# The first super-block's mixer in a loop of its own, with the items of all four engines in another order

## The chip, the cores and the metric

One Trainium2 chip, all 8 of its cores, each with one of the 8 prompt sequences and 16 of the 128 decoding sequences. No core talks to another. The metric is the device time of the slowest core in microseconds (us); the profile shows one execution on the slowest core (core 3).

## What is computed

One layer of a hybrid decoder. The part that the change touches is the Mamba-2 mixer: a projection of the normed input, a causal convolution of width 4, and the chunked state-space sum in chunks of 128 tokens.

```python
def _ssd(x, dt, A, Bm, Cm, h0):
    ...
    a_cs = jnp.cumsum(dt * A, axis=2)
    ...
    decay = jnp.exp(jnp.where(causal[:, :, None, None], diff, -jnp.inf))
    cb = jnp.einsum('bcqgn,bcsgn->bcqsg', Cm, Bm).astype(jnp.float32)
    w_in = cb[..., None] * decay * dt[:, :, None]
    y_diag = jnp.einsum('bcqsgr,bcsgrp->bcqgrp', w_in, x)
    ...
    st = jnp.einsum('bcsgn,bcsgrp->bcgrpn', Bm, xw).astype(jnp.float32)
    ...
    y_off = jnp.einsum('bcqgn,cbgrpn->bcqgrp', Cm, h_prev) * jnp.exp(a_cs)[..., None]
```

Then y gets `d_skip * x`, is gated by `silu(z)`, normed within each of 8 groups, and goes through `w_ssd_out`. Beside it a pooling mixer runs over `v` (windows 2, 4, 8, 16, each with a 256x256 matrix of its own, `w_pool_group`). Both are merged by sigmoid gates. Ahead of the mixer and behind it lies a SwiGLU FFN.

## The kernel before, in words

A core's 2176 tokens are done in two super-blocks: `SBS[0]` with 1024 prompt tokens, `SBS[1]` with 1024 prompt tokens and the 128 decoding tokens. Each runs through FFN 1, mixer, pooling and merge, FFN 2 and the embedding gate. Within the mixer the work is cut into 16 units, one per group (8) and half of 512 tokens (2); `Unit.i` runs from 0 to 15. Weights come in slabs into six slots of SBUF (and a seventh small one for `pg`); `load` (L1673) on GpSimd's queue waits until the slot's last reader is done, then issues.

Every engine runs its own program, written out by hand in order: `pe_program`, `act_program`, `dve_program`, `pool_program`, `sp_program`. An instruction waits for the events named ahead of it. PSUM has 8 banks; `take` (L344) gives the next bank of a ring and waits until what was in it has been read. In the first mixer the projections and three of the four convolution tiles turn in the ring `k.dense` (banks 0 to 2), all else in `k.narrow` (banks 3 to 7).

What a unit needs, in the order of the data:

- TensorE projects six tiles of 128 channels, 8 matmuls of 512 columns each (`proj`, items 0 to 3 for x, B and C, 4 and 5 for z). ScalarE copies 0 to 3 into `pre16` (`pre`, L904) and takes Silu of 4 and 5 (`silu_z`, L1005).
- GpSimd puts the last three columns of the unit before in front (`tails`), TensorE convolves (`conv`, 64 matmuls of 32x32), ScalarE takes Silu with the bias (`silu_x`, L1026).
- TensorE turns x and B to tokens and multiplies C with B (`turn`, L491, L497), ScalarE copies the first two (`to_tokens`, L909, L912), VectorE weighs x (`weigh`, L1381), TensorE forms the chunk states (`states`), VectorE chains the four chunks (`states`, L1422), ScalarE copies them to bf16 (`state_out`, `state_out2`, L961, L966).
- GpSimd prepares the four decay arguments (`lbm`, L1746), TensorE spreads the cumulated decay (`decay`), VectorE adds (L1365), ScalarE takes Exp (`decay_w`, L950), VectorE multiplies with C·B (`w_out`, L1398), TensorE sums inside the chunk (`y_sum`) and from the state before it (`y_before`).
- VectorE puts y together in two halves (`y_inside` L1306, `y_out` L1317, `y_add` L1324), GpSimd gates it (`gate_y`, L1754), ScalarE squares (`square`, L978), TensorE sums the squares (`group_norm`), ScalarE takes the root (`group_rs`, L986, L988), VectorE writes y (`group_norm`, L1351).

The four `mixer` loops (L622, L1052, L1503, L1791) go over one index i and issue, in step i, the items of unit i (`un`), of unit i-1 (`u1`) and of unit i-2 (`u2`), as `around` gives them; the same loop serves both super-blocks. Ahead of the units stands the chain that makes dt and its cumulated sum, once for each half of 512 tokens: `dt_sum` on TensorE, `dt_one` on ScalarE (L858 to L863), `dt_one` on VectorE (L1261 to L1289), `dt_two` on ScalarE, `dt_turn` on TensorE (L432 and 32 small matmuls), `dt_two` on VectorE (L1294). In the first mixer TensorE issues `dt_turn` of the first half behind all six projections of unit 0.

At the end, TensorE does `pool_v` for gi 3 (at i 16), gi 2 (at i 17) and, behind the mixer, gi 1: 4 tiles of 8 matmuls each. Then `pool_g(sb, 3)` reads the slab `pg`, and `merge_a` the slabs `gab` 0 and `so` 0. VectorE does `pool_stage(sb, 3)`, two scans and a difference (L1469, L1472). GpSimd loads `v` at i 14 and, at i 16, these three, in five DMAs of 512 KB:

```python
            if i == 14:
                load(s, ('v', 1)); load(s, ('v', 0))
            if i == 16:
                load(s, ('so', 0)); load(s, ('gab', 0))
            if i == (18 if s else 16):
                ...
                load(s, ('pg',))
```

Of the kernel before, what the change touches and what calls it, by code (L numbers as in the profile page):

```python
# [9 lines left out]
ALU = mybir.AluOpType  # L10
# [352 lines left out]
def pe_program(k, e):  # L363
# [119 lines left out]
    def turn(un):  # L483
# [8 lines left out]
        i.then_inc(mm_done.up(('x_tm', u)), 1)  # L492
        p = k.take(pe, ('B_tm', u), k.narrow)
# [4 lines left out]
        i.then_inc(mm_done.up(('B_tm', u)), 1)  # L498
        p = k.take(pe, ('CB', u), k.narrow)
# [42 lines left out]
    def states(un):  # L542
        u = un.u
        pe.wait_ge(act_done, ('B_tm', u))
        pe.wait_ge(dve_done, ('xw', u))
        for c0 in (0, 2):
            p = k.take(pe, ('dS', u, c0), k.narrow)
            for c in (c0, c0 + 1):
                i = mm(p[:, (c - c0) * 256:(c - c0 + 1) * 256], k.B_tm[:, c, :], k.xw[:, c, :])
            i.then_inc(mm_done.up(('dS', u, c0)), 1)  # L550

    def y_sum(un):
        u = un.u
        xc = k.xc[un.i % 2]
# [9 lines left out]
    def y_before(un):  # L564
        u = un.u
        xc = k.xc[un.i % 2]
        for pr in range(2):
            p = k.take(pe, ('yo', u, pr), k.narrow)
            pe.wait_ge(act_done, ('ST16', u))
            for c in range(4):  # L570
                cs = slice(c * 128, (c + 1) * 128)
                i = mm(p[:, cs], k.ST16[:, c, pr * 128:(pr + 1) * 128], xc[:, 3, cs])
            i.then_inc(mm_done.up(('yo', u, pr)), 1)
# [10 lines left out]
    def y_state(un, q):  # L584
# [8 lines left out]
        i.then_inc(mm_done.up(('yo', un.g, q), ('y', u)), 1)  # L593
        pe.wait_ge(pool_done, ('Bm', un.g, q))
# [27 lines left out]
    def mixer(sb):  # L622
        units = sb.units
        last_t = len(sb.ts) - 1
        k.dense, k.narrow = (0, 1, 2), (3, 4, 5, 6) if sb.s else (3, 4, 5, 6, 7)
        pe.wait_ge(k.const_in, 'all')
        pe.wait_ge(k.constb_in, 'all')
        dt_sum(sb, sb.parts[0])
        norm(sb, 'mix', last_t, k.narrow)
        for i in range(len(units) + 2 + sb.s):  # L630
            un, u1, u2, s0, s1, s2, s3 = around(units, i)
            if i == 2 and sb.s:
                dt_turn(sb, sb.parts[2])
            if u2:
                y_before(u2)
            if s2:
                y_sum_s(s2)
            if u1 and sb.s:
                decay_pair(u1, (0, 1))
            if un:  # L640
                proj(un, (0, 1))
            if s0:
                proj(s0, (0, 1))
            if s1:
                decay_s(s1)
            if u1:
                turn(u1)
            if s1:
                turn_s(s1)
            if un:  # L650
                proj(un, (2, 3))
            if s0:
                proj(s0, (2, 3))
            if i == 1:
                dt_turn(sb, sb.parts[1])
            if i == 1 and sb.s:
                dt_sum(sb, sb.parts[2])
            if u1:
                states(u1)
            if i == 17 and sb.first:  # L660
                pool_v(sb, 2, k.dense)
            if i == 17 and sb.s:
                pool_v(sb, 3, k.dense, (0,))
            if i == 18:
                pool_v(sb, 3, k.narrow, (1,))
            if s1:
                y_state(s1, 0)
            if s2:
                y_state(s2, 2)
            if u2:  # L670
                group_norm(u2, k.narrow)
            if s3:
                group_norm(s3, k.narrow if i < 18 else (7,))
            if un:
                proj(un, (4, 5))
            if s0:
                proj(s0, (4, 5))
            if un and i:
                decay(un, (0, 1))
            if i == 0:  # L680
                dt_sum(sb, sb.parts[1])
                dt_turn(sb, sb.parts[0])
            if un and i:
                decay(un, (2, 3))
            if s1:
                y_state(s1, 1)
            if s2:
                y_state(s2, 3)
            if un:
                conv(un)  # L690
            if s0:
                conv_s(s0)
            if u1:
                y_sum(u1)
            if i == 0:
                decay(un, (0, 1, 2, 3))
            if i == 16 and sb.first:
                pool_v(sb, 3, k.dense)

# [111 lines left out]
def act_program(k, e):  # L811
# [94 lines left out]
    def to_tokens(un):  # L906
        u, nch = un.u, un.nch
        act.wait_ge(mm_done, ('x_tm', u))
        e.copy(k.x_tm[:, :, :, :], k.of(('x_tm', u))[:, :].bitcast(BF16)[:, 0:1024].rearrange("p (c e d) -> p c e d", c=8, e=2)).then_inc(  # L909
            act_done.up(('x_tm', u)), 1)  # L910
        act.wait_ge(mm_done, ('B_tm', u))
        e.copy(k.B_tm[:, :, :], k.of(('B_tm', u))[:, :].bitcast(BF16)[:, 0:512].rearrange("p (c d) -> p c d", c=4)).then_inc(  # L912
            act_done.up(('B_tm', u), ('out', ('B_tm', u))), 1)

# [1263 lines left out]
```

## Time and profile before

| what | value |
|---|---|
| median of 3 runs | 2357.83 us (2356.18 to 2578.79) |
| the profiled execution | 2357.53 us |
| its span on the slowest core, first to last instruction | 2355.9 us |
| spans of the eight cores | 2344.0 to 2355.9 us |
| granted TensorE clock, mean of each core | 0.971 to 0.975 |
| busy in the span: TensorE, VectorE, ScalarE, GpSimd | 92%, 45%, 40%, 26% |

Durations below come from the profiled execution. PE is TensorE, PEld its weight load, DVE VectorE, ACT ScalarE, POOL GpSimd, SP SyncE. A row of the timeline merges neighbours of one line: start, duration from the first start to the last end, engine, line, operation, tiles, shape, count, and in brackets the idle time before it and who ended it. All matmuls are issued from line 368, so they are told apart by tiles and shapes.

### The profile page before, as it was taken

The numbers are of one execution on the slowest core, as the hardware profiler recorded it, in microseconds if no ns is written. First come the engines' busy times: TensorE is split into PE (matmuls) and PEld (weight loads), VectorE is DVE, ScalarE is ACT, GpSimd is POOL, SyncE is SP. The second block draws the span as 40 slices with busy tenths as digits, with TensorE's granted clock in tenths as the row PEclk, the third lists the DMA queues.
The fourth block names the chain that finished last, engine by engine and source line by source line (L and its number), as shares of the span: only waits on it lengthen the run. The fifth ranks groups of instructions, "written<-read, shape, count | busy, mean of one in ns | idle before, by whom it ended". The sixth has DMA issues, their size and how long they took to land.

```text
span 2355.9 us, 41548 instructions; the slowest of 8 cores (2344.0 to 2355.9 us)
## 1 busy us (share of the span) xinstructions
PE 2164.9 (92%) x15058; PEld 1078.4 (46%) x15058; DVE 1071.4 (45%) x2060; ACT 947.3 (40%) x1699; POOL 602.8 (26%) x637
## 2 busy tenths in 40 slices
PE   6999889998999999989999878887878999999996
PEld 2444444444444444434554444444444555455543
DVE  2111478888523311263221476777778323422134
ACT  3110479896211211262110467776773311311124
POOL 2000135454100000031000246766672100000003
PEclk9999899999999999999999989999989999999998
DMA  9745535347774437279445416766668674333422
GB/s 156 104 57 75 121 47 87 68 82 105 97 143 74 75 54 108 45 170 197 63 68 76 126 34 151 160 149 152 145 148 166 98 141 74 60 61 51 73 45 81
DMA packets 217879, 234.93 MB, mean 100 GB/s; under 512 B 18224, under 2 KB 179984, under 8 KB 217552
## 3 DMA queue, kind: packets, MB, share of 16 engines
q0 software_dynamic: 174112, 139.78, 42.3%
q1 hardware_dynamic: 43568, 92.48, 12.5%
q8 instruction: 126, 2.06, 0.3%
q14 instruction: 73, 0.60, 0.1%
HBM read 331.73 MB, written 40.28 MB: 158 GB/s over the span
## 4 chain that ended last, share of the span: by engine, by line
PE 75%; DVE 11%; issue 6%; ACT 5%; POOL 1%; DMA 1%; SPq 1%; DVEq 0%; ACTq 0%; POOLq 0%
PE bank L368 74%; DVE sb_arena L1422 2%; DVE sb_arena L1398 2%; DVE sb_xn L1230 1%; ACT sb_arena L1026 1%; DVE sb_arena L1351 1%; DMA sb_arena<-xT 1%; DVE sb_arena L1433 1%; DVE sb_arena L1230 1%; ACT sb_arena L822 1%; DVE sb_S L1422 1%; ACT sb_arena L909 1%; PE bank L491 1%; ACT sb_arena L904 1%; SPq L1945 1%
## 5 line engine op out<-in xcount | busy, mean ns | idle before, releaser
L368 PE MATMUL bank<-sb_xn,sb_wsl 128*128 128x512 bf16 (+1 forms) x5232 | 1023.0, 351 | 31.5 <-DVE sb_arena L1433 17.7
L368 PEld LDWEIGHTS bank<-sb_xn,sb_wsl 128*128 128x128 bf16 x5232 | 472.4, 99 | 538.8 <-issue 68.9
L368 PE MATMUL bank<-sb_arena 128*128 128x512 bf16 (+5 forms) x2888 | 407.4, 290 | 73.5 <-DVE sb_arena L1433 13.2
L368 PE MATMUL bank<-sb_arena,sb_wsl 128*128 128x512 bf16 (+1 forms) x2096 | 405.9, 349 | 1.1 <-DVE sb_arena L1616 0.9
L1240 DVE TENSOR_TENSOR sb_arena<-bank,sb_arena 128x512 bf16<-128x512 f32 (+1 forms) x220 | 134.3, 612 | 480.5 <-PE bank L368 479.9
L843 ACT ACTIVATE sb_arena<-bank 128x512 f32<-128x512 f32 (+1 forms) x220 | 116.8, 533 | 506.6 <-PE bank L368 475.4
L368 PEld LDWEIGHTS bank<-sb_arena 128*128 128x128 bf16 (+2 forms) x2888 | 205.5, 102 | 250.5 <-issue 107.3
L368 PEld LDWEIGHTS bank<-sb_arena,sb_wsl 128*128 128x128 bf16 x2096 | 190.5, 99 | 200.5 <-issue 3.6
L368 PE MATMUL bank<-sb_xn,sb_arena 128*128 128x512 bf16 (+1 forms) x1168 | 226.2, 350 | 1.9 <-DVE sb_xn L1230 1.8
L822 ACT ACTIVATE sb_arena<-sb_arena 128x512 bf16<-128x512 f32 (+1 forms) x200 | 100.2, 556 | 290.7 <-DVE sb_arena L1252 222.2
L1252 DVE SCALAR_TENSOR_TENSOR sb_arena<-bank,sb_arena 128x512 f32<-128x512 f32 (+1 forms) x80 | 48.9, 611 | 244.7 <-PE bank L368 244.7
L368 PEld LDWEIGHTS bank<-sb_xn,sb_arena 128*128 128x128 bf16 x1168 | 105.5, 99 | 115.3 <-issue 8.8
L1746 POOL TENSOR_TENSOR sb_arena<-sb_farp,sb_arena 128x512 f32<-128x512 f32 x128 | 129.9, 1043 | 49.2 <-DVE sb_arena L1294 49.2
L1563 DVE SCALAR_TENSOR_TENSOR sb_arena<-sb_arena,bank 128x512 f32<-128x512 f32 (+1 forms) x80 | 48.5, 607 | 196.0 <-PE bank L368 196.0
L1754 POOL TENSOR_TENSOR sb_arena<-sb_arena 128x512 f32<-128x512 f32 x64 | 91.4, 1447 | 172.7 <-DVE sb_arena L1324 172.7
L1139 ACT ACTIVATE sb_arena<-bank 128x512 f32<-128x512 f32 (+1 forms) x80 | 42.7, 534 | 230.4 <-PE bank L368 225.0
L368 PE MATMUL bank<-sb_arena,sb_one 128*128 128x512 bf16 (+1 forms) x280 | 77.3, 365 | 37.0 <-ACT sb_arena L822 27.4
L1680 POOL DMA_DIRECT2D sb_wsl<-w_gu x30 | 26.4, 883 | 313.3 <-PE bank L368 312.7
L1230 DVE SCALAR_TENSOR_TENSOR sb_xn<-sb_arena,sb_vec 128x512 bf16<-128x512 f32 (+1 forms) x120 | 75.0, 696 | 68.8 <-ACT sb_arena L830 68.8
L1365 DVE TENSOR_TENSOR sb_arena<-bank,sb_arena 128x512 f32<-128x512 f32 x128 | 79.7, 683 | 47.8 <-PE bank L368 47.3
L1026 ACT ACTIVATE sb_arena<-bank,sb_vec 128x512 bf16<-128x512 f32 x128 | 77.4, 688 | 52.3 <-PE bank L368 52.3
L1680 POOL DMA_DIRECT2D sb_wsl<-w_in x52 | 46.3, 897 | 177.3 <-PE bank L368 177.3
(158 smaller groups left out, 1949.0 us busy)
## 6 DMA issues: line engine op xcount, KB each, us to landing
sb_wsl<-w_gu POOLq DMA_DIRECT2D x25, 1024.0 KB, 15.9
sb_wsl<-w_in POOLq DMA_DIRECT2D x20, 1024.0 KB, 13.7
sb_wsl<-w_in POOLq DMA_DIRECT2D x32, 512.0 KB, 15.4
sb_arena<-ssm SPq DMA_DIRECT2D x32, 512.0 KB, 5.2
o_ssm_s<-sb_arena SPq DMA_DIRECT2D x32, 512.0 KB, 4.2
sb_arena<-w_gu POOLq DMA_DIRECT2D x13, 1024.0 KB, 13.9
sb_wsl<-w_d POOLq DMA_DIRECT2D x9, 1024.0 KB, 12.5
hscr<-sb_arena SPq DMA_DIRECT2D x4, 2048.0 KB, 8.1
```

The costliest lines, as they stand in the source:

```text
L368: return e.matmul(out, l, r, start=start, stop=stop)
L822: e.activation(k.sq[:, j, 0:n], src[:, j, lo:lo + n], AF.Square).then_inc(act_done.up(('sq', s, nm, t, j)), 1)
L843: e.activation(k.tmpA[len(silus) % 2][:, 0:n], k.of(('gate',) + name)[:, 0:n], AF.Silu).then_inc(act_done.up(('silu',) + name, ('out', ('g ...
L1026: e.activation(xc[:, j, 0:n], k.of(('conv', u, j))[:, 0:n], AF.Silu, bias=k.vec[:, VC['conv_b'] + un.idx[j]:VC['conv_b'] + un.idx[j] + 1]) ...
L1230: e.scalar_tensor_tensor(dst[:, j, lo:lo + n], src[:, j, lo:lo + n], vcol(nm, j), k.rs[:, 0:n], ALU.mult, ALU.mult).then_inc(dve_done.up(( ...
L1240: e.tensor_tensor(k.hid[:, jt + q, lo:lo + n], k.of(('up',) + name)[:, 0:n], k.tmpA[turn_of(k, name) % 2][:, 0:n], ALU.mult).then_inc(dve_ ...
L1252: e.scalar_tensor_tensor(hm, k.of(name)[:, 0:n], 0.5, hm, ALU.mult, ALU.add).then_inc(dve_done.up(('hd', s, f, ct * 4 + m, t), ('out', nam ...
L1365: e.tensor_tensor(k.lbm[:, r, 0:n], k.of(('dec', u, r))[:, 0:n], k.lbm[:, r, 0:n], ALU.add).then_inc(dve_done.up(('arg', u, r), ('out', (' ...
L1422: e.scalar_tensor_tensor(dst[:, cols], src[:, cols], cd[:, 4 * g + r, un.part.c0 + c:un.part.c0 + c + 1], dS[:, c % 2 * 256 + r * 64:c % 2 ...
L1680: e.dma_start(out=k.wsl[n][:, k0:k0 + nk, at0:at0 + ncol], in_=k.dram[t][r0:r0 + nk * 128, c0:c0 + ncol].rearrange("(kc p) n -> p kc n", p ...
L1746: e.tensor_tensor(k.lbm[:, r, 0:n].rearrange("p (c q) -> p c q", c=nch), k.farp[:, :].unsqueeze(1).to_broadcast([128, nch, 128]), k.tm[:, ...
L1754: e.tensor_tensor(k.y2[:, j, 0:n], k.y2[:, j, 0:n], k.sz[un.i % 2][:, j, 0:n], ALU.mult).then_inc(pool_done.up(('y2', u, j)), 1)
```

## The change

`around` is replaced by `near`, which gives the units i+1 (`nx`), i, i-1, i-2 and i-3. Helpers that did two or four parts in a row take the part as an argument (`turn` becomes `turn_x`, `turn_b`, `turn_cb`; `to_tokens` becomes `tokens_x`, `tokens_b`; `states`, `y_before`, `decay_w`, `square`, `silu_z`, `silu_x`, `y_inside`, `y_out`, `y_add`, `group_norm`, `decay`, `w_out`, `lbm`, `gate_y` take an index). `y_add` now waits for its own half alone:

```diff
-    def y_add(un):
+    def y_add(un, j):
         u, n = un.u, un.n
-        dve.wait_ge(dve_done, ('yd', u, 1))
-        dve.wait_ge(dve_done, ('yoe', u, 1))
-        for j in range(2):
-            e.tensor_tensor(k.y2[:, j, 0:n], k.y2[:, j, 0:n], k.yoe[:, j, 0:n], ALU.add).then_inc(dve_done.up(('ye', u, j)), 1)
+        dve.wait_ge(dve_done, ('yd', u, j))
+        dve.wait_ge(dve_done, ('yoe', u, j))
+        e.tensor_tensor(k.y2[:, j, 0:n], k.y2[:, j, 0:n], k.yoe[:, j, 0:n], ALU.add).then_inc(dve_done.up(('ye', u, j)), 1)
```

`tokens_x` and `tokens_b` also wait until the last unit's readers of `x_tm` and `B_tm` are done, `y_sum` for `x_tm`, `y_before` for block 3 of the Silu. Each engine's mixer gets a loop for the first super-block, and an `else` with the old order for the second. The four new loops, TensorE's first:

```diff
+        if sb.first:
+            for i in range(-1, len(units) + 2):
+                nx, un, u1, u2, u3 = near(units, i)
+                if un:
+                    proj(un, (1,))
+                if i == 1:
+                    dt_turn(sb, sb.parts[1])
+                if u1:
+                    states(u1, 0)
+                if u2:
+                    group_norm(u2, k.narrow)
+                if un:
+                    proj(un, (4,))
+                if i == -1:
+                    dt_turn(sb, sb.parts[0])
+                if un:
+                    proj(un, (5,))
+                if i == 0:
+                    decay(un, (0, 1, 2, 3))
+                if un and un.i:
+                    decay(un, (1,))
+                if u1:
+                    states(u1, 2)
+                    y_sum(u1)
+                if i == 16 and sb.first:
+                    pool_v(sb, 3, k.dense)
+                if un:
+                    conv(un)
+                if u1:
+                    y_before(u1, 0)
+                    y_before(u1, 1)
+                if nx:
+                    proj(nx, (0,))
+                if un and un.i:
+                    decay(un, (3,))
+                if un:
+                    turn_x(un)
+                    turn_b(un)
+                if un and un.i:
+                    decay(un, (2,))
+                if nx:
+                    proj(nx, (3,))
+                if i == -1:
+                    dt_sum(sb, sb.parts[1])
+                if nx:
+                    proj(nx, (2,))
+                if un:
+                    turn_cb(un)
+                if i == 16 and sb.first:
+                    pool_v(sb, 2, k.dense)
+                if nx and nx.i:
+                    decay(nx, (0,))
```

ScalarE:

```diff
+        if sb.first:
+            for i in range(-2, len(units) + 3):
+                nx, un, u1, u2, u3 = near(units, i)
+                if u1:
+                    decay_w(u1, 0)
+                if un:
+                    pre(un, (0,))
+                if u1:
+                    tokens_x(u1)
+                if i == 1:
+                    dt_two(sb, sb.parts[1])
+                if i == -2:
+                    dt_two(sb, sb.parts[0])
+                if u1:
+                    decay_w(u1, 2)
+                    decay_w(u1, 3)
+                    decay_w(u1, 1)
+                if i == 17 and sb.first:
+                    pool_v(sb, 3)
+                if u1:
+                    tokens_b(u1)
+                if u2:
+                    square(u2, 0)
+                if un:
+                    pre(un, (3,))
+                if i == 1:
+                    dt_three(sb, sb.parts[1])
+                if i == -1:
+                    dt_three(sb, sb.parts[0])
+                if u2:
+                    square(u2, 1)
+                if i == 0:
+                    dt_one(sb, sb.parts[1])
+                if un:
+                    pre(un, (1,))
+                    pre(un, (2,))
+                if i == 17 and sb.first:
+                    pool_v(sb, 2)
+                if u2:
+                    group_rs(u2)
+                if un:
+                    silu_z(un, 0)
+                    silu_z(un, 1)
+                if u1:
+                    state_out(u1)
+                    state_out2(u1)
+                if un:
+                    silu_x(un, 0)
+                    silu_x(un, 2)
+                    silu_x(un, 3)
+                    silu_x(un, 1)
```

VectorE:

```diff
+        if sb.first:
+            for i in range(0, len(units) + 3):
+                nx, un, u1, u2, u3 = near(units, i)
+                if u2:
+                    states(u2, (3,))
+                    y_inside(u2, 0)
+                    y_inside(u2, 1)
+                    y_out(u2, 0)
+                    y_add(u2, 0)
+                if i == 0:
+                    dt_two(sb, sb.parts[0])
+                if u1:
+                    decay(u1, (3,))
+                    decay(u1, (2,))
+                if u2:
+                    y_out(u2, 1)
+                if i == 1:
+                    dt_one(sb, sb.parts[1])
+                if u2:
+                    y_add(u2, 1)
+                if u1:
+                    weigh(u1)
+                    w_out(u1, (0,))
+                    w_out(u1, (1,))
+                if i == 1:
+                    dt_two(sb, sb.parts[1])
+                if u1:
+                    w_out(u1, (2,))
+                    w_out(u1, (3,))
+                if un:
+                    decay(un, (0,))
+                if i == 17 and sb.first:
+                    pool_stage(sb, 3)
+                if u1:
+                    states(u1, (0, 1))
+                if u2:
+                    group_norm(u2, (0,))
+                    group_norm(u2, (1,))
+                if u1:
+                    states(u1, (2,))
+                if un:
+                    decay(un, (1,))
```

GpSimd:

```diff
+        if sb.first:
+            for i in range(0, len(units) + 6):
+                nx, un, u1, u2, u3 = near(units, i)
+                if i == 15 and s == 0:
+                    pool_tails(sb, 3)
+                if un and un.i:
+                    tails(un)
+                if un and un.p == 0 and un.g >= 1 and un.g < 7:
+                    load(s, ('cv', un.g + 1)); load(s, ('z', un.g + 1))
+                if i == (22 if s else 20):
+                    if s:
+                        pool.wait_ge(mm_done, ('dS', (1, 7, 2), 3, 2))
+                        pool.wait_ge(dve_done, ('y2', (1, 7, 2)))
+                    load(s, ('pg',))
+                if un and un.p == 0 and un.i:
+                    diag(sb, un.g)
+                if i == 15:
+                    load(s, ('v', 1)); load(s, ('v', 0))
+                if i == 16 and s == 0:
+                    pool.wait_ge(mm_done, ('conv', (0, 7, 1), 3))
+                    e.tensor_copy(k.tail16[:, 7, :, :], k.pre16[:, :, 512:515]).then_inc(pool_done.up(('tailsave', (0, 7, 1))), 1)
+                if u2:
+                    gate_y(u2, 0)
+                if i == 17 and s == 0:
+                    pool_tails(sb, 2)
+                if u2:
+                    gate_y(u2, 1)
+                if un:
+                    lbm(un, (0, 1))
+                    lbm(un, (2, 3))
+                if i == 19:
+                    load(s, ('so', 0)); load(s, ('gab', 0))
```

## Rows read from the trace of the kernel before

**Rows 1.** Busy time by stretch: us, then busy us (count) of each engine, PEclk, DMA share

```profile
348.00:548.00 200.00, 191.56 (x1976) 98.68 (x1983) 173.96 (x408) 182.08 (x293) 101.70 (x110) 1.00 0.48 83
```

**Rows 2.** What TensorE waited for, 240 to 600 us: total, times, longest

```profile
PE bank L368 <- DVE sb_arena L1381: 8.0, 13, 4.2
PE bank L368 <- DVE sb_S L1422: 4.6, 14, 0.4
PE bank L368 <- ACT sb_arena L859: 4.6, 1, 4.6
...
PE bank L368 <- issue: 2.9, 1, 2.9
```

**Rows 3.** Timeline of TensorE, one unit

```profile
433.39 1.13 PE L368 MATMUL bank<-sb_arena,sb_DGs 32*32 32x512 bf16 x64
434.46 1.27 PE L368 MATMUL bank<-sb_arena 128*64 128x128 bf16 x24
435.57 3.62 PE L368 MATMUL bank<-sb_xn,sb_wsl 128*128 128x512 bf16 x16
...
443.91 0.60 PE L368 MATMUL bank<-sb_arena 128*128 128x256 bf16 x4 [0.38 <-DVE sb_arena L1381]
...
449.73 1.13 PE L368 MATMUL bank<-sb_arena,sb_DGs 32*32 32x512 bf16 x64
```

**Rows 4.** Timeline of the other engines in the same unit

```profile
432.72 2.48 DVE L1365 TENSOR_TENSOR sb_arena<-bank,sb_arena 128x512 f32<-128x512 f32 x4
...
434.65 2.42 ACT L1026 ACTIVATE sb_arena<-bank,sb_vec 128x512 bf16<-128x512 f32 x4 [1.22 <-PE bank L368]
...
437.08 1.28 ACT L950 ACT_TABLE_LOAD   x1
...
440.25 2.81 POOL L1754 TENSOR_TENSOR sb_arena<-sb_arena 128x512 f32<-128x512 f32 x2 [5.36 <-DVE sb_arena L1324]
...
442.54 1.23 DVE L1381 TENSOR_TENSOR sb_arena<-bank,sb_arena 128x1024 bf16<-128x1024 bf16 x1 [1.84 <-ACT sb_arena L909]
...
448.37 0.85 DVE L1422 SCALAR_TENSOR_TENSOR sb_S<-sb_arena,bank 128x64 f32<-128x64 f32 x4
```

**Rows 5.** Timeline of the mixer's start

```profile
268.36 10.52 PE L368 MATMUL bank<-sb_xn,sb_wsl 128*128 128x512 bf16 x48
...
280.36 0.68 DVE L1289 TENSOR_TENSOR sb_arena<-sb_arena 96x512 f32<-96x512 f32 x1
...
297.31 2.85 PE L368 MATMUL bank<-sb_xn,sb_wsl 128*128 128x512 bf16 x8
...
298.79 0.69 DVE L1261 TENSOR_TENSOR sb_arena<-sb_arena 96x512 f32<-96x512 f32 x1
...
306.45 0.68 DVE L1289 TENSOR_TENSOR sb_arena<-sb_arena 96x512 f32<-96x512 f32 x1
...
314.90 1.13 PE L368 MATMUL bank<-sb_arena,sb_DGs 32*32 32x512 bf16 x64 [0.42 <-DVE sb_S L1422]
```

**Rows 6.** Timeline of the mixer's end

```profile
547.91 1.13 PE L368 MATMUL bank<-sb_arena,sb_DGs 32*32 32x512 bf16 x64
...
557.60 1.82 POOL L1680 DMA_DIRECT2D sb_wsl<-w_so  x2
...
561.14 0.91 POOL L1680 DMA_DIRECT2D sb_arena<-w_pg  x1
...
571.00 4.76 POOL L1754 TENSOR_TENSOR sb_arena<-sb_arena 128x512 f32<-128x512 f32 x2 [8.94 <-DVE sb_arena L1324]
...
584.74 1.89 PE L368 MATMUL bank<-sb_arena 128*128 128x512 bf16 x8
```

**Rows 7.** DMA issued between 561.1 and 562 us: size, us to landing

```profile
sb_arena<-w_pg POOLq DMA_DIRECT2D x1, 512.0 KB, 17.1
```

**Rows 8.** Busy time by stretch, columns as in rows 1

```profile
296.00:300.00 4.00, 3.92 (x11) 1.53 (x12) 2.99 (x5) 3.01 (x4) 0.00 (x0) 0.59 0.02 4
...
563.00:570.00 7.00, 7.00 (x40) 3.44 (x39) 3.78 (x6) 2.34 (x4) 0.00 (x0) 1.00 1.26 148
```

More of the change, by code:

```diff
@@ L540, in decay_s, with states @@
         i.then_inc(mm_done.up(('epm', u)), 1)
-    def states(un):
+    def states(un, c0):
         u = un.u
@@ L562, in y_sum, with y_before @@
             i.then_inc(mm_done.up(('y', u, pr)), 1)
-    def y_before(un):
+    def y_before(un, pr):
         u = un.u
         xc = k.xc[un.i % 2]
[L567 to L573, printed above, removed]
+        p = k.take(pe, ('yo', u, pr), k.narrow)
+        pe.wait_ge(act_done, ('ST16', u))
+        pe.wait_ge(act_done, ('xc', u, 3))
+        for c in range(4):
+            cs = slice(c * 128, (c + 1) * 128)
+            i = mm(p[:, cs], k.ST16[:, c, pr * 128:(pr + 1) * 128], xc[:, 3, cs])
+        i.then_inc(mm_done.up(('yo', u, pr)), 1)
     def y_sum_s(un):
@@ L629, in mixer @@
         norm(sb, 'mix', last_t, k.narrow)
[L630 to L698, printed above, removed]
@@ L945, in decay_w @@
             return
-        for r in range(4):
-            act.wait_ge(dve_done, ('arg', u, r))
-            if un.i:
-                act.wait_ge(mm_done, ('y', un.sb.units[un.i - 1].u, 1))
-            e.activation(k.W[:, r, 0:n], k.lbm[:, r, 0:n], AF.Exp).then_inc(act_done.up(('dec', u, r)), 1)
+        act.wait_ge(dve_done, ('arg', u, r))
+        if un.i:
+            act.wait_ge(mm_done, ('y', un.sb.units[un.i - 1].u, 1))
+        e.activation(k.W[:, r, 0:n], k.lbm[:, r, 0:n], AF.Exp).then_inc(act_done.up(('dec', u, r)), 1)
     def state_out(un):
@@ L1208, in last_unit, with near @@
     return sb.units[-1].smp.u if sb.s else sb.units[-1].u
-def around(units, i):
-    u = [units[i - d] if 0 <= i - d < len(units) else None for d in range(4)]
-    return u[:3] + [x.smp if x else None for x in u]
+def near(units, i):
+    return [units[i - d] if 0 <= i - d < len(units) else None for d in range(-1, 4)]
 def dve_program(k, e):
@@ L1361, in decay @@
             return
-        for r in range(4):
+        for r in rs:
             dve.wait_ge(mm_done, ('dec', u, r))
@@ L1408, in states @@
             dve.wait_ge(pool_done, 'S zero')
-        for c in range(4):
+        for c in cs:
             src = k.S[:, g, :] if c == 0 else k.Sv[:, c - 1, :]
@@ L1742, in lbm @@
             return
-        for r in range(4):
+        for r in rs:
             if un.i:
```

536 lines of the change are left out of this document (322 added, 214 removed).

## The prediction

> **What bounds the kernel now.** I read the busy time per stretch first, then what TensorE waited for, then one unit of the first mixer instruction by instruction, then the two ends of that mixer. In its steady part (348 to 548 us) TensorE is busy 191.6 of 200 us, ScalarE 182.1, VectorE 174.0 [rows 1]: three engines within 10% of each other, TensorE first. What it waits for there is short and repeats: VectorE's weighed x (L1381) and its last chunk state (sb_S, L1422, 4.6 us in 14 times); besides that there is a single stall of 4.6 us at the mixer's start (ACT L859) and one of 2.9 us put down to "issue", which no instruction explains [rows 2].
>
> One unit, from convolution to convolution, takes 449.73 - 433.39 = 16.34 us [rows 3]. By starts, TensorE's work in it is: convolution 1.07, the inside and the before products (24 matmuls) 1.11, three pairs of projections of 3.45 each, and some 2.6 for transposes, C·B, states, norm and decays. The waits are the 0.38 in brackets ahead of the states and the 0.33 of sb_S [rows 2, 3], each with 0.17 more since a matmul's shown end outlasts the start spacing, and 0.14 ahead of the convolution: 1.2 us. So TensorE alone needs 15.15 us a unit, and that is the floor of any order.
>
> **The change, part by part.** The helper splits add no matmul, activation or vector operation; all items of a unit remain, and so do the two table loads per unit of ScalarE (Exp/Ln, then Silu). The second mixer issues as before, except that the add of y (L1324) waits per half; that can save VectorE a release (0.14, below) between the second product and the first add, in each of 16 units. It is late there only in part of them: I take -0.5 us (0 to -2).
>
> *Steady part.* In the new order TensorE, after the convolution, has y_before of the unit before (8 of the 24 matmuls, 0.43) and then the next unit's projection 0, in the bank that convolution block 0 leaves; the first Silu must be out. Silu starts 434.65 - 433.39 = 1.26 after the convolution's start and the first of the four, which overlap to 2.42 in all, is out 0.69 later [rows 4], and a release costs 0.14 (weigh ends at 442.54 + 1.23 = 443.77, the states start at 443.91): projection 0 starts at 1.26 + 0.69 + 0.14 = 2.09, where TensorE is free at 1.07 + 0.43 = 1.50. That is a new wait of 0.59. A second chain ends at nearly the same place: states part 2 is issued 0.9 before the convolution, VectorE starts on it 0.52 later (0.39 for two matmuls of 256 columns to end, 0.13 for the release), then does states 2 (0.85), decay 1 (2.48 / 4 = 0.62) and states 3 (0.85), 2.2 in all with the overlap of neighbours [rows 4], and y_before's second bank waits for that: 0.14 + 0.52 + 2.2 + 0.22 for the half itself = 3.1 against 0.90 + 2.09 = 2.99, so 0.1 more. The transposes of x then start 1.94 later and find all four Silus done (2.42). On ScalarE the path from the Silus through table load (1.28 [rows 4]), four Exps, four copies and two squares (5.5 by the start spacings of the same operations today) to the norm's matmul is 1.26 + 2.42 + 6.8 + 0.14 = 10.65 after the convolution's start, and TensorE comes there at 10.7 by itself: no wait, but only 0.1 of slack. Its other old waits go: weigh now has 1.5 us of room, and S is not on the path. New unit: 15.15 + 0.59 + 0.1 = 15.8 us, 0.53 less than 16.34. Between the convolutions of unit 1 (314.90) and unit 15 (547.91) lie 14 units [rows 5, 6]: -7.4 us. Bounds: at the floor of 15.15 it is -16.7; above, no gain if ScalarE's 182.1 / 200 x 16.34 = 14.9 us of work a unit gets two more waits of 0.7, so -17 to +1.
>
> *Start of the mixer.* Now TensorE covers the chain that makes dt of part 0 with 48 projection matmuls (268.36 to 278.8) [rows 5]. In the new order dt_turn of part 0 stands ahead of all projections, and its input is ready when VectorE ends L1289, at 281.04 [rows 5]. TensorE stands from 268.4 to 281.1, 12.7 us, and then runs on the low clock for a while: behind the 4.6 us stall of today eight matmuls at 297.31 took 2.85 us, where sixteen take 3.62 [rows 3, 5]. By the spacings above I reach convolution 0 at 297.2, some 8 us later. But convolution 1 hangs on the dt chain of part 1 on VectorE, which starts at 298.79 now, behind the decays of unit 0, and ends at 307.1 (306.45 + 0.68). In the new order it starts behind four decays at about 299.1 and ends at 307.5; then turn of dt at 308.1, states, projections 4 and 5, y_sum: convolution 1 at 314.4 to 315.2, against 314.90. So the 8 us fall into cover for a wait that was there: 0 us, from -1 (y_sum 0 is then already done) to +4 (a longer low clock delays the decays, and with them the chain).
>
> *End of the mixer.* GpSimd issues the loads of so 0, gab 0 and then pg. Now this is at 557.60 to 562.05, behind the gating of unit 14 [rows 6], 8.6 us after the end of the last convolution (548.97). In the new loop they are at i == 19 and 20: behind both gatings of unit 15. I count from the end of the last convolution. TensorE: states of unit 15 at 7.7, norm 8.6, y_sum done 10.7, pool_v 3 (four tiles of 8 matmuls, 6.9, and 0.6 for the low clock) to 18.2, then y_before of unit 15. VectorE multiplies and adds its two halves by 21.4. GpSimd then gates the second half, beside VectorE's scans. Alone one half takes 1.4 us; today's two took 4.76 instead of 2.81 [rows 4, 6]. So the second takes 1.4 to 3.3, and the first load is issued at 23.1 to 25.0; I take 24.1. From the first issue to the landing of pg, the last of five loads, it is now 561.14 + 17.1 - 557.60 = 20.6 us [rows 6, 7], in which the DMA engines are full (share 1.26) [rows 8], so issuing them together elsewhere takes the same. pg lands at 44.7. Who waits: pool_g 3 on TensorE, now at 584.74 - 548.97 = 35.8, just behind pool_v 1. Everything else ahead of it would be done by 35.5 (pool_v 2 waits 2.3 us for ScalarE, whose copies stand behind unit 15's squares). So TensorE idles 9 us and starts 8.9 later than today. Behind such a wait it runs at the lower of its two levels, 1.2 GHz: from 296 to 300 us the granted clock was 0.59 on the mean, of which the 0.50 of the low level lasted 3.3 us [rows 8], half of it lost: 1.6. Together +10.5; bounds: +6 (gate at its quickest, landing 2 us sooner, no low clock to speak of) to +14. The stage behind it is TensorE's own, so nothing gives this back.
>
> What the row shows of the gate beside the scan is 4.76 us for two halves [rows 6]. The Trainium skill (SBUF — State Buffer, Who interferes with whom) has a VectorE instruction with two SBUF inputs contend with a GpSimd one that reads SBUF, as an exclusive lock: the loser waits for the whole instruction. By that rule the second gate would wait out one scan and the first issue would come at the late end, 25.0 or later, which makes the sum 0.9 us larger; by the quick row it is 1.0 smaller.
>
> **Sum.** The profiled execution took 2357.5 us (span 2355.9 and 1.6 around it), 0.3 under the median of the runs. 2357.5 + 0 (start) - 7.4 (14 units) + 10.5 (end) - 0.5 (second mixer) = 2360.1 us: the gain of the loop is spent on a load that comes late.
>
> **Rivals.** (a) pg does not bind: the five loads land before TensorE has done pool_v 1, for instance as two of them overlap better with no other traffic. Then the end gains about 0.3 instead of losing 10.5 and the time is 2349. Against it: the engines are full today in the same 17 us with nothing else on them; for it: only that landing and issue are known from one place. (b) The loop reaches the floor because Silu's bank wait falls into a gap I count twice: 14 x 1.2 = -16.7, with the end +10.5: 2351. For it: 0.59 is one single wait of small terms; against it: 0.1 us of slack on ScalarE. (c) Slower: the loop gains nothing or loses. Place: ScalarE between the last Silu and the second square, L978. It has 14.9 of work in 15.8 and now stands in the circle convolution - Silu - table load - Exp - square - norm - projections 4, 5 - convolution. If gating of half 1 ends later than my 8.8 after the convolution by over 1.1 us (the row with 3.3 a half shows that it can beside other VectorE work), square, norm and all behind slip: each further 0.5 us gives 14 x 0.5 = 7. It decides from 1.1 us on; at 1.6 us more the time is 2367, at 2.1 it is 2374. (d) The change doesn't do what it says for the path: waits only move, the unit stays at 16.34: 2367.5.
>
> **Chances.** Forecast (loop gains 3 to 11, pg late by 6 to 14) 0.55; (a) 0.14; (b) 0.1; (c) 0.1; (d) 0.08; other 0.03. The forecast's own range is 2354 to 2367. The range for 8 in 10 goes from (a) with a good loop to (c) and (d) with the late gate: 2346 to 2372. A measurement of this kernel tells about 2% (47 us) from no change; none of the cases comes near it, as it would take 3 us a unit. Faster by over 2%: 0.01; within: 0.96; slower by over 2%: 0.03.
>
> **What would show it.** Right: starts of convolutions 15.7 to 15.9 us apart; TensorE's waits in the loop on the Silu of block 0 (today's ACT L1026) of some 0.4 each, none on the weighing; TensorE idle from 268.4 to about 281; convolution 1 at 315 within 1; issue of so 0 some 24 us behind the last convolution and an unexplained TensorE wait of 8 to 10 us ahead of pool_g 3, with the clock down to half behind it. Wrong: a unit over 16.2 us or under 15.4; convolution 1 later than 319; pool_g 3 starting right behind pool_v 1.

## The result and the profile after

The changed kernel takes 0.54% longer: ratio 1.0054, 95% interval 1.0036 to 1.0072, no difference by the bound of 2%. Its profiled execution took 2367.99 us (span 2366.1, on core 6) beside 2357.5 (span 2355.9, on core 3) before. The median over all its executions, 2460.92 us, holds some in which the cores of a die ran at a lower clock; neither a ratio nor anything below rests on those, and e2 has only two others, too few for a ratio. The forecast was 2360 in a range of 2346 to 2372.

Waits of TensorE on the slowest core, 240 to 600 us (engine and line, what it waited for: total us, times, longest), answering to [rows 2]:

```profile
PE bank L368 <- DMA sb_arena<-w_pg: 13.6, 1, 13.6
PE bank L432 <- DVE sb_arena L1424: 12.7, 1, 12.7
PE bank L368 <- DVE sb_S L1554: 6.1, 14, 0.8
PE bank L368 <- issue: 2.1, 2, 1.9
```

Two long waits are new: on dt at the start (DVE L1424, which ends the chain that makes dt), and on pg at the end. The waits on weigh are gone, as forecast; those on the states (L1554) remain. The timeline of the start, TensorE, answers to [rows 5]:

```profile
281.70 1.03 PE L432 MATMUL bank<-sb_ident_f,sb_arena 32*128 32x32 f32 x8 [12.66 <-DVE sb_arena L1424]
...
298.03 1.13 PE L368 MATMUL bank<-sb_arena,sb_DGs 32*32 32x512 bf16 x64
...
315.39 1.13 PE L368 MATMUL bank<-sb_arena,sb_DGs 32*32 32x512 bf16 x64
```

Convolution 0 comes 9.0 us later than before (298.03 against 288.99), convolution 1 only 0.5 later (315.39 against 314.90). In the mean over the cores it is 9.9 and 1.3 us: most of the 12.66 us of idle fell into cover. One unit, all engines, answers to [rows 3, 4]:

```profile
410.83 0.95 PE L368 MATMUL bank<-sb_arena 128*128 128x256 bf16 x18
...
411.39 0.85 DVE L1554 SCALAR_TENSOR_TENSOR sb_arena<-sb_arena,bank 128x64 f32<-128x64 f32 x4 [0.62 <-PE bank L368]
...
411.71 1.14 PE L368 MATMUL bank<-sb_arena,sb_DGs 32*32 32x512 bf16 x64
...
412.33 0.83 ACT L1046 CAST sb_arena<-sb_arena 128x768 bf16<-128x768 f32 x1 [0.50 <-DVE sb_arena L1554]
412.76 0.84 DVE L1554 SCALAR_TENSOR_TENSOR sb_S<-sb_arena,bank 128x64 f32<-128x64 f32 x4
...
413.31 0.83 PE L368 MATMUL bank<-sb_arena 128*128 128x128 bf16 x8 [0.46 <-DVE sb_S L1554]
...
414.22 1.67 PE L368 MATMUL bank<-sb_xn,sb_wsl 128*128 128x512 bf16 x7
...
427.74 1.13 PE L368 MATMUL bank<-sb_arena,sb_DGs 32*32 32x512 bf16 x64
```

The unit is 427.74 - 411.71 = 16.03 us. TensorE waits 0.46 ahead of y_before (the eight matmuls of 128 columns at 413.31). Its first half starts 0.15 behind ScalarE's copy of states 1 to 3 (412.33 + 0.83 = 413.16), its second behind VectorE's states 3 (ends 413.60). A row "x7" of a projection has one record missing. In the ninth unit stands a stall that the profile puts down to "issue", with the clock low behind it (four matmuls in 1.88 us):

```profile
432.85 1.88 PE L368 MATMUL bank<-sb_xn,sb_wsl 128*128 128x512 bf16 x4 [1.90 <-issue]
```

The end, GpSimd and TensorE, answers to [rows 6]:

```profile
543.13 1.13 PE L368 MATMUL bank<-sb_arena,sb_DGs 32*32 32x512 bf16 x64
...
566.47 1.27 POOL L1938 TENSOR_TENSOR sb_arena<-sb_arena 128x512 f32<-128x512 f32 x1 [0.69 <-ACT sb_arena L1057]
567.67 1.81 POOL L1865 DMA_DIRECT2D sb_wsl<-w_so  x2
...
571.21 0.91 POOL L1865 DMA_DIRECT2D sb_arena<-w_pg  x1
571.23 7.07 PE L368 MATMUL bank<-sb_xn,sb_wsl 128*128 128x512 bf16 x31
...
579.57 0.88 POOL L1865 DMA_DIRECT2D sb_wsl<-w_po  x1 [0.43 <-issue]
...
591.87 3.57 PE L368 MATMUL bank<-sb_arena 128*128 128x512 bf16 x8 [13.57 <-DMA sb_arena<-w_pg]
595.24 2.63 PE L368 MATMUL bank<-sb_xn,sb_wsl 128*128 128x512 bf16 x8
```

The first load goes out 567.67 - 543.13 - 1.06 = 23.5 us behind the last convolution's end, where it was 8.6. TensorE has done pool_v 1 at 578.3 and stands until pg is there, 20.4 us behind its own issue (17.1 before [rows 7]):

```profile
sb_arena<-w_pg POOLq DMA_DIRECT2D x1, 512.0 KB, 20.4
```

Busy time by stretch (us, busy us and count of each engine, granted clock, DMA share, GB/s), as [rows 8]: the engines are full, and the clock is at its lower level, 1.2 GHz, until TensorE has run a while again. Eight matmuls took 3.57 and the next eight 2.63 us where 1.89 is usual, 2.4 us in all.

```profile
576.00:581.00 5.00, 2.30 (x11) 0.86 (x9) 4.51 (x9) 1.97 (x4) 1.21 (x3) 1.00 1.17 128
...
586.00:592.00 6.00, 0.13 (x1) 0.13 (x2) 3.59 (x7) 0.00 (x0) 0.33 (x2) 0.50 1.18 148
592.00:600.00 8.00, 7.95 (x26) 3.16 (x27) 0.00 (x0) 4.63 (x6) 0.00 (x0) 0.70 0.53 88
```

Where the time went is best read as a mean over the eight cores of each profiled execution. The table has, from the timelines, the starts of convolution 1, of convolution 15 and of pool_g 3, then the mean span (all in us), and the ratio of the timed runs to the kernel before, with its 95% interval. The times are of one execution each; the ratios are of several. The experiments stand in it too.

| kernel | conv 1 | conv 15 | pool_g 3 | span | ratio |
|---|---|---|---|---|---|
| before | 313.1 | 543.1 | 579.6 | 2350.5 | |
| changed | 314.5 | 541.9 | 590.0 | 2361.1 | 1.0054 (1.0036 to 1.0072) |
| e1 loads early | 314.3 | 541.7 | 577.6 | 2345.6 | 0.9978 (0.9964 to 0.9992) |
| e2 before, loads late | 313.6 | 543.8 | 594.3 | 2368.1 | none |
| e3 pg first | 315.0 | 541.1 | 576.4 | 2357.9 | 1.0035 (1.0022 to 1.0049) |
| e4 start | 316.0 | 541.6 | 577.4 | 2346.7 | 0.9995 (0.9985 to 1.0005) |
| e5 states 2 ahead | 315.1 | 539.6 | 575.1 | 2342.8 | 0.9977 (0.9966 to 0.9988) |
| e6 start 2 | 312.5 | 538.2 | 573.6 | 2344.3 | 0.9985 (0.9975 to 0.9995) |
| e7 projection 0 ahead | 314.3 | 545.4 | 581.3 | 2353.4 | 1.0001 (0.9990 to 1.0013) |
| e8 e5 and e6 | 312.8 | 537.6 | 573.6 | 2347.0 | 0.9994 (0.9954 to 1.0034) |
| e9 e5 and CB | 314.3 | 539.7 | 575.7 | 2344.0 | 0.9974 (0.9964 to 0.9985) |
| e10 CB alone | 315.1 | 544.2 | 579.7 | 2349.4 | 0.9988 (0.9979 to 0.9997) |
| e11 e9 and start 3 | 311.3 | 536.4 | 572.5 | 2342.7 | 0.9976 (0.9954 to 0.9998) |
| e12 pg alone late | 314.4 | 540.9 | 576.4 | 2345.9 | 0.9983 (0.9971 to 0.9995) |

Changed less before: +1.3 at convolution 1, -2.5 over the 14 units, +11.6 from convolution 15 to pool_g 3, together +10.4 there, and +10.6 in the span.

### The profile page after: what moved, and what is told of

Same layout as the page of the kernel before. It is cut to its first block, busy times and chain, and to the rows that moved or that the text cites. A ratio compares the mean times of both kernels' runs of the same rounds, so it can differ in the third digit from the quotient of the medians.

```text
span 2366.1 us, 41161 instructions; the slowest of 8 cores (2355.3 to 2366.1 us)
## 1 busy us (share of the span) xinstructions
PE 2150.7 (91%) x14838; PEld 1080.2 (46%) x15058; DVE 1075.9 (45%) x2060; ACT 946.7 (40%) x1697; POOL 598.4 (25%) x637
## 4 chain that ended last, share of the span: by engine, by line
PE 78%; DVE 8%; issue 5%; ACT 5%; DMA 2%; POOL 1%; SPq 0%; DVEq 0%; ACTq 0%; POOLq 0%
PE bank L368 77%; DVE sb_arena L1554 1%; DVE sb_xn L1365 1%; DMA sb_arena<-w_pg 1%; DMA sb_arena<-xT 1%; ACT sb_arena L1103 1%; DVE sb_arena L1365 1%; DVE sb_arena L1565 1%; DVE sb_arena L1483 1%; DVE sb_S L1554 1%; PE bank L491 1%; DVE sb_arena L1530 1%; ACT sb_arena L894 1%; SPq L2159 0%; DVE sb_arena L1497 0%
## 5 line engine op out<-in xcount | busy, mean ns | idle before, releaser
L368 PE MATMUL bank<-sb_xn,sb_wsl 128*128 128x512 bf16 (+1 forms) x5098 | 1009.9, 351 | 39.6 <-DVE sb_arena L1565 18.1
L368 PE MATMUL bank<-sb_arena 128*128 128x512 bf16 (+4 forms) x2862 | 410.2, 290 | 83.0 <-DMA sb_arena<-w_pg 13.6
L1938 POOL TENSOR_TENSOR sb_arena<-sb_arena 128x512 f32<-128x512 f32 x64 | 85.6, 1347 | 149.5 <-DVE sb_arena L1456 133.5
L1865 POOL DMA_DIRECT2D sb_wsl<-w_gu x30 | 26.4, 882 | 313.7 <-PE bank L368 313.6
## 6 DMA issues: line engine op xcount, KB each, us to landing
sb_wsl<-w_gu POOLq DMA_DIRECT2D x25, 1024.0 KB, 15.2
```

The source lines that it names most:

```text
L368: return e.matmul(out, l, r, start=start, stop=stop)
L1865: e.dma_start(out=k.wsl[n][:, k0:k0 + nk, at0:at0 + ncol], in_=k.dram[t][r0:r0 + nk * 128, c0:c0 + ncol].rearrange("(kc p) n -> p kc n", p ...
L1938: e.tensor_tensor(k.y2[:, j, 0:n], k.y2[:, j, 0:n], k.sz[un.i % 2][:, j, 0:n], ALU.mult).then_inc(pool_done.up(('y2', u, j)), 1)
```

## The experiments

All but e2 are made from the changed kernel; e4 to e11 have e1's edit too.

**Are the late loads the loss?** e1 issues them as before; e2 puts only them late in the kernel before.

```
e1, GpSimd, first mixer:
-if i == 19:
-    load(s, ('so', 0)); load(s, ('gab', 0))
-if i == 20: load(s, ('pg',))        (top of the loop's body)
+if i == 16:
+    load(s, ('so', 0)); load(s, ('gab', 0))
+    load(s, ('pg',))
e2, kernel before:
-if i == 16: so 0, gab 0, pg
+if i == (16 if s else 17): so 0, gab 0
+if i == (18 if s else 17): pg
```

> The changed kernel with one thing undone: so 0, gab 0 and pg are issued at i == 16, behind unit 14's gating, as in the kernel before. Theory (the late pg costs the gain of the loop): pool_g 3 starts 36 to 37.5 us after conv 15's start instead of 46.3 to 49.8, TensorE's idle 10.7 to 14.3 ahead of it goes to under 1, the unit stays at 16.03, and the time is 2355 to 2358 beside 2358 before and 2370 for the change: ratio to before 0.997 to 1.001. Rival (the new order of the end, unit 15's y work behind pool_v 3, costs by itself): pool_g 3 stays at 40 or more behind conv 15 and the ratio above 1.002.

> The kernel before with the same three loads moved behind unit 15's gating, nothing else. Theory: pool_g 3 goes from conv 15 + 36.1 to 37.0 to + 46 to 50, TensorE idles 9 to 13 us on pg, time 2358 + 9 to 13 = 2367 to 2371, ratio 1.004 to 1.0055. Rival (the wait is the new loop's): ratio 0.999 to 1.001.

e1: pool_g 3 is back at conv 15 + 35.8, no wait on pg is left, and the time is 0.22% under the kernel before, at the quick end of the expected ratio. (In us it is quicker than expected: 2352.4 in the profiled execution, for 2355 to 2358.) TensorE there, core 4:

```profile
570.78 7.07 PE L368 MATMUL bank<-sb_xn,sb_wsl 128*128 128x512 bf16 x32
577.68 1.97 PE L368 MATMUL bank<-sb_arena 128*128 128x512 bf16 x8
579.49 1.89 PE L368 MATMUL bank<-sb_xn,sb_wsl 128*128 128x512 bf16 x8
```

e2: the kernel before loses 14.7 us at pool_g 3 and 17.6 in the mean span by the same edit; its two executions took 2374.3 and 2378.0 us. That is more than the 9 to 13 expected: on core 4 its two gates took 4.76 us, and the first load went out 26.7 us behind the last convolution's end (575.54 against 547.80 + 1.06), where the changed kernel has 23.5. The wait, core 4:

```profile
PE bank L368 <- DMA sb_arena<-w_pg: 13.9, 1, 13.9
```

So the place of three load calls is the whole loss; the new order of unit 15's work has no part in it (conv 15 to pool_g 3 is 35.8 us in e1 and 36.5 in the kernel before).

**Is it lateness or what is queued ahead?** e3 issues pg ahead of so 0 and gab 0 at the late place; e12 leaves pg alone late and has the other four loads early.

```
e3: if i == 19: load pg; load so 0; load gab 0
e12: if i == 16: load so 0; load gab 0
     if i == 19: load pg
```

> The changed kernel with pg issued ahead of so 0 and gab 0 at the late place. If the loads share the DMA engines and come one behind the other, pg lands about 8 us after its issue, pool_g 3 runs at conv 15 + 36 to 38, but merge_a's first product then waits for gab 0, which lands where pg landed before (24 us behind the first issue): only pool_g 3's own 2 to 3.6 us are won, time 2366 to 2369. Rival (pg's own small transfer is slow wherever it stands): pool_g 3 stays at + 46 or more and nothing is won. Second rival (each load lands some 10 us behind its own issue): 8 to 11 us are won, 2359 to 2362.

> The changed kernel with so 0 and gab 0 early, at i == 16 as in e1, and pg alone left at the late place behind unit 15's gating. Theory (the cost is the 2 MB queued ahead of pg, not the late place): pg is issued at conv 15's end + 23 to 24 and, with nothing ahead of it, lands 9 to 10 us later as in e3, at conv 15's start + 34 to 35; TensorE reaches pool_g 3 at + 35 to 36, so no wait over 1 us and the time within 2 us of e1's 2353. Rival (any load issued that late costs): pool_g 3 at + 40 or more, 2358 or more.

In e3 pg landed 9.8 us behind its issue on the slowest core (5.7 to 10.2 over the eight) and pool_g 3 ran at + 35.3. Then TensorE stood for gab 0 (read from `w_in`), which now was the last to land:

```profile
578.75 1.97 PE L368 MATMUL bank<-sb_arena 128*128 128x512 bf16 x8
592.73 3.57 PE L368 MATMUL bank<-sb_xn,sb_wsl 128*128 128x512 bf16 x8 [12.02 <-DMA sb_wsl<-w_in]
```

Only 3.2 us of mean span were won against the changed kernel, as the first theory has it; both rivals are out. In e12 pg landed after 7.8 us (6.4 to 7.8 over the cores) and nothing waited for it, pool_g 3 at + 35.5:

```profile
sb_arena<-w_pg POOLq DMA_DIRECT2D x1, 512.0 KB, 7.8
```

A late pg alone costs nothing that can be measured. The price is that of the five loads issued together at the late place, 5 x 512 KB = 2.6 MB, on DMA engines that moved 128 and 148 GB/s in the rows above.

**Is the start covered?** e4, e6 and e11 move dt_turn and the dt sums behind more and more of unit 0's projections; e6 and e11 move ScalarE's dt steps to match.

```
e4, TensorE:  -if i == -1: dt_turn(part 0)
              +if i == 0: dt_turn(part 0)      (ahead of proj 1)
e6, TensorE:  at i == 0, behind proj 4: dt_sum(part 1), dt_turn(part 0)
    ScalarE:  dt_three(part 0) at i == 0 for i == -1
e11, TensorE: at i == 0, behind proj 5: dt_turn(part 0), decay, dt_sum(part 1)
     ScalarE: dt_two(part 0) behind the four copies, dt_three(part 0)
              and dt_one(part 1) behind the gating Silu
```

> e1 with the turn of dt (dt_turn of part 0) moved on TensorE from ahead of all projections of unit 0 but 0 and 4 to behind projections 0, 3, 2 and part 1's dt sums (before, it stood behind all 48 matmuls). Conv 0 starts near 289 to 291 instead of 297 to 298. Theory of the prediction (the start is covered: conv 1 waits for the chain of the first unit on VectorE and ScalarE): conv 1 within 1.5 us of e1's 314 to 315, time within 2 us of e1. Rival (conv 1 follows conv 0): conv 1 at 306 to 308 and the time 6 to 8 us under e1.

> e1 with the turn of dt and part 1's dt sums behind projections 0, 3, 2, 1 and 4 of unit 0 on TensorE, and ScalarE's dt_three behind its first two projections' copies. TensorE has 40 products ahead of the wait for dt, the sums end with the norm at 287, then proj 5 and the decay: conv 0 at 291 to 293 instead of 296 to 297.5. If conv 1 follows conv 0 by TensorE's own 17.3 us, as in e1 and e4, conv 1 is at 308.5 to 310.5 and the time 4 to 6 us under e1's 2353. Rival (the start is covered by VectorE's chain for part 1, as predicted): conv 1 stays at 313.5 to 315 and the time is e1's.

> e9 with the start in the order of the kernel before: all six projections of unit 0 ahead of the turn of dt on TensorE, ScalarE's copies of the projections ahead of dt_two, part 1's dt sums behind unit 0's decay and ScalarE's dt_one for them behind the gating Silu. Conv 0 at 286 to 290, and if conv 1 follows conv 0 in this loop (17 us behind it in e1, e4 and e6), or VectorE's dt chain that starts at 291 to 292 instead of 299, conv 1 at 307 to 310 instead of 314, time 4 to 7 us under e9's. Rival (start covered whatever its order, as predicted): conv 1 at 313 to 315, time that of e9.

e4 did not bring convolution 0 forward at all (296.6 to 300.3): with dt_turn out of the way TensorE waited for part 1's dt sums, whose input is the last tile of the norm on VectorE, and that stands behind the dt chain. Its timeline:

```profile
281.00 5.27 PE L368 MATMUL bank<-sb_xn,sb_wdt 128*96 128x512 bf16 x8 [9.89 <-DVE sb_xn L1365]
```

So it missed what was expected and does not test the cover; convolution 1 followed convolution 0 by 17.3 us as in e1, and the time was 0.17% over e1's. e6 brought convolution 0 to 293.9 to 296.5, less than expected, because ScalarE's copies stood behind dt_two and dt_one (two waits of TensorE of 4.4 and 4.3 us), and convolution 1 came 1.7 us ahead of e1's. e11 brought convolution 0 to 288.3 to 290.9, near its place before the change, and convolution 1 to 311.3 in the mean, 3.0 ahead of e9's. The gap between the two was 17.3 in e1, 16.9 to 17.4 in e6, 20.9 to 22.5 in e11 and 25.9 in the kernel before. So the start was not wholly covered: of the 7.5 us by which convolution 0 came earlier than in e9, 3.0 reached convolution 1. On what convolution 1 hangs, e11 cannot tell, as it moved VectorE's chain for part 1 with it: on the slowest core this ended at 301.3 us for 307.3 in e9. In e1, e4 and e6 too the two moved together. The ratio of e11 does not show the 3 us (0.9976 against 0.9974 for e9), but one of its nine executions took 2373.4 us; the mean of the other eight is 2350.6, that of e9's eight is 2352.6.

**What sets the unit?** Three edits on TensorE alone.

```
e5:  states(u1, 2) from ahead of y_sum to ahead of proj(un, (5,))
e7:  proj(nx, (0,)) from behind y_before to ahead of it
e9:  e5, and turn_cb(un) from behind proj(nx, (2,)) to ahead of it
e10: turn_cb moved as in e9, without e5
e8:  e5 and e6
```

> The changed kernel with early loads (as e1), and on TensorE the states products of part 2 one projection earlier, ahead of proj 5. Theory (the unit of 16.03 is set by the chain states part 2 on TensorE, states 2 and 3 on VectorE, ScalarE's copy of them, y_before): VectorE's states 2 starts 0.5 us earlier, y_before no longer waits (0.46 now), the unit falls to 15.5 to 15.8, time 3 to 6 us under e1's 2353. Rival (VectorE or ScalarE work itself sets the unit): unit 15.95 to 16.05, another wait takes the place, time that of e1.

> e1 with projection 0 of the next unit ahead of y_before on TensorE. This shows the wait on Silu's bank that the prediction had put ahead of projection 0: Silu of block 0 ends about 2.0 us behind conv's start and conv ends at 1.14, so projection 0 waits 0.8 to 0.9 for ScalarE, while the wait of 0.46 ahead of y_before goes: unit 16.03 + 0.4 = 16.3 to 16.5, time 4 to 7 us over e1. Rival (no wait for the Silu bank): unit 15.5 to 15.7, time 5 us under e1.

> e5 (states part 2 one projection earlier) and the CB products ahead of projection 2 on TensorE. Theory (two loops of nearly one length hold the unit: TensorE from y_before to states part 2, then VectorE's states 2 and 3; and VectorE from w_out to states 3, then TensorE from y_before to CB): e5 opened the first, CB earlier opens the second, and only together they pay: VectorE's idle 0.46 ahead of w_out and TensorE's 0.30 ahead of y_before go, unit 15.5 to 15.8 instead of 16.03 to 16.07, 3 to 7 us under e1 and e5 (2345 to 2350). Rival (ScalarE's or VectorE's own work, 15.1 to 15.2 busy with its gaps, sets the unit): 15.95 to 16.05 again.

> e1 with the CB products ahead of projection 2, states part 2 left where it was. Two-loop theory: the loop through TensorE's states part 2 still holds, the unit stays at 15.9 to 16.05 and the time at e1's 2353. Rival (CB was the only thing late): unit 15.5 to 15.8 here too.

> e5 and e6 together. If both theories hold, their gains add: 8 to 11 us under e1, 2342 to 2346, faster than the kernel before by 0.5 to 0.7%. If only one holds, 3 to 6 us under e1.

e7 came out as expected: the unit is 16.27 and 16.55 by turns instead of 15.84 and 16.04, and TensorE waits for Silu. The wait is there (1.3 us a unit, for 0.8 to 0.9 expected), and the changed kernel hides it behind y_before. Waits of e7 (TensorE, 330 to 535 us):

```profile
PE bank L368 <- ACT sb_arena L1103: 15.4, 12, 1.4
```

e5 fell: VectorE no longer waits for states part 2, and the unit is 15.86 and 16.08 all the same. In its place VectorE waits at w_out for CB (e5; lines are one higher than in the changed kernel):

```profile
DVE sb_arena L1531 <- PE bank L368: 5.5, 12, 0.5
```

e9 took that one away too, and the unit stayed: 15.86 and 16.08. Now VectorE's norm waits for ScalarE's root, and ScalarE for TensorE (e9):

```profile
DVE sb_arena L1484 <- ACT sb_arena L1068: 4.2, 12, 0.4
...
ACT sb_arena L1104 <- PE bank L368: 5.6, 13, 0.5
ACT sb_arena L977 <- remote: 4.4, 12, 0.9
```

My theory of two loops fell with it. That a third loop of the same length runs through ScalarE is argued from these waits; no run tests it. e10 was worse than either theory said, 15.84 and 16.64: in the longer units the CB products waited 0.44 us for the bank that VectorE's y_out (L1450) had not left. In e9 VectorE is busy 15.13 and ScalarE 15.22 of 16.00 us:

```profile
405.00:421.00 16.00, 15.23 (x162) 8.18 (x163) 15.13 (x34) 15.22 (x25) 10.07 (x12) 1.00 0.44 62
```

What e5's profile has over e1's, 2.9 us over the 14 units, is not in the regular unit but in the ninth: 15.91 in the mean over the cores where e1 has 18.46. How much of that is the edit's is open. Four kernels share the loop, and one execution of each gave 18.85 (changed), 18.46 (e1), 17.52 (e3) and 18.02 (e12); e9 and e11, which have e5's edit, gave 16.57 and 16.41, with up to 17.6 on single cores; and the ratio of e5 is e1's.

The DMA records show something beside every such stall. Between 318 and 535 us the eight cores of all kernels but e7 (whose waits for Silu are as long) have 77 gaps of TensorE over 0.9 us. Each of them ends 1.2 to 1.6 us behind the end of a 16 KB packet of the queue that the profile calls "instruction" (q8), where such packets come 4 to 22 us apart. That speaks for TensorE waiting for its own program there, which is argued and not shown: no run changed what that queue does, and why the ninth unit is hit most is not shown.

e8 had the unit of e5 and pool_g 3 4.0 us ahead of e1's, but one of its seven executions took 2381.8 us where the others took 2346.7 to 2356.5, and its ratio is too wide to tell anything.

## Why the prediction was right, and by how much not

The class and the range held, the range partly by luck. The likeliest number was some 10 us low: the timed ratio means +12.7 us (8.5 to 17 by its interval), the forecast said +2.6. The 2368 to 2373 us measured lie outside the forecast's own narrower range (2354 to 2367) and inside the wide one only by the room left for rivals (c) and (d), neither of which came. Two terms were mis-sized, both the same way. Step by step, in means over the cores:

- **Start, 0 us forecast, +1.3 measured.** TensorE's idle (12.66 against 12.7), convolution 0 (298.03 against 297.2) and convolution 1 (315.39 against 314.4 to 315.2) came nearly as worked out. The reason given, that convolution 1 hangs on part 1's dt chain, is not tested by itself: in all experiments on the start the chain moved with convolution 0. Beside the kernel before it looks right in the main. e11 has convolution 0 at the same place (288.86 against 288.99), the chain's end 5.8 us earlier (301.3 against 307.1) and convolution 1 3.8 us earlier (311.07 against 314.90). e11 also shows that the cover was not whole.
- **Steady part, -7.4 forecast, -2.5 measured.** The regular unit is 15.94 (16.04 and 15.84 by turns) against 16.38 before by the same count: 0.44 won where 0.53 was forecast, -6.2 us over 14. The forecast of 15.8 had Silu's bank as the wait of 0.59. In the trace the wait is 0.46 ahead of y_before, for ScalarE's copy of the states, which I had left out of that chain, and then for states 3; projection 0 starts at 414.22, 2.51 behind the convolution, when by the prediction's own count (2.09) the Silu is out. e7 shows the Silu wait itself. The other 3.7 us are two places that the forecast had not counted: the first two units behind the start (16.62 and 16.35), and the stall in the ninth unit, whose mean is 18.85, 3.0 above the pattern, and 19.6 to 19.9 on the cores with the longest spans. Together the 14 units hold 4.3 us above the regular ones, in the kernel before 0.6: it has such a stall too [rows 2], but on two cores only. This is the larger of the two misses, and most of it is a term that the forecast put at nothing. Of rival (c) nothing is seen: squares and gates were in time.
- **End, +10.5 forecast, +13.8 measured** (11.6 to pool_g 3's start and 2.2 of low clock behind it, against 8.9 and 1.6). The mechanism is shown by e1 and e2, and rival (a) is out. The first issue came at 23.9 for 24.1 (23.5 on core 6). The Trainium skill (SBUF — State Buffer, Who interferes with whom) has the shared port as a lock for the whole instruction, and the order of issue decides who blocks. The trace agrees with that, and not with how I used it: the gate was issued at 566.47, ahead of the scan at 566.74, and kept its 1.27 us, while the scan took 3.17 where the next took 2.29. (A later first scan, with no gate beside it, took 2.31.)

```profile
566.74 3.17 DVE L1601 TENSOR_TENSOR_SCAN sb_arena<-sb_one,sb_arena 128x1039 f32<-128x1039 f32 x1 [0.48 <-ACT sb_arena L1057]
...
569.84 2.29 DVE L1601 TENSOR_TENSOR_SCAN sb_arena<-sb_one,sb_arena 128x1039 f32<-128x1039 f32 x1
```

  What was too small is the time from the first issue to the landing of pg: 22.9 us in the mean (21.0 to 24.7 over the cores) for 20.6. That figure was read on one core of the kernel before; its eight cores have 19.3 to 22.4, 21.1 in the mean. It is 2.3 of the 2.7 us that are missing up to pool_g 3. An obvious suspect is po 0: its slab now comes free while the five loads are under way, and its 1 MB is issued among them at 579.57. The trace of e1 speaks against it. There po 0 was issued only when pg had landed, on every core, and the five loads took as long, 22.8 us in the mean (20.1 to 24.8). Its core 2 has pg's issue at 556.38, po 0's at 580.32, and

```profile
sb_arena<-w_pg POOLq DMA_DIRECT2D x1, 512.0 KB, 21.3
```

  Why five loads take some 2 us longer than in the kernel before stays open.
- **Second mixer, -0.5 forecast.** From pool_g 3 to the end the mean is 1771.1 us, 1770.9 before, with the 2.2 of low clock in the first: -2.0 without it. The same stretch takes 1767.7 to 1773.7 us in the experiments other than e3, so this says nothing, and it was not tested by itself.

In means over the cores the sum is +1.3 - 2.5 + 13.8 - 2.0 = +10.6 us, the change of the mean span. The timed ratio, of the slowest core, means +12.7; the 2 us between them are inside its interval.

## What to carry to other kernels

A loop that is made shorter pays only where what follows it is ready sooner: list every transfer whose issue stands in the rewritten loop, count its landing from the new place, and count the bytes queued ahead of it. Take the time to landing from all cores and not from one. Three calls moved behind one more unit's gating turned a gain of 0.2% (e1) into a loss of 0.5%. When three engines are as nearly full as here (15.1 to 15.2 of 16.0 us in e9), taking away the wait that the trace names can leave the unit as it was: another takes its place. Marks in the timelines of all cores say in which stage a few us went; the timed ratio, with an interval of 5 us or more here, does not.

The quickest kernels here are e1, e5, e9 and e11, at 0.9974 to 0.9978 with overlapping intervals: e1's edit is what is worth having.

## What was not expected of the hardware

- 512 KB landed 6.4 to 7.8 us behind its issue when issued alone (e12, eight cores) and 5.7 to 10.2 us at the head of five (e3). Behind four others it took 15.3 to 22.6 us (eight cores each of the kernel before, the changed one, e1 and e2).
- Stalls put down to "issue" came in one fixed unit of the loop, on all cores of the changed kernel, and made that unit 1.3 to 4.0 us longer. All 77 such gaps end 1.2 to 1.6 us behind the end of a 16 KB packet of the "instruction" queue.
- After 10 to 14 us of idle the granted clock was at 0.50 and TensorE lost 2.4 us on the slowest core before it was back, on top of a wait of 13.6.
